# The last pair's stage of a hybrid attention and recurrence layer, laid out anew

**Trace summary.** One profiled execution on the slowest core, in us unless ns is written; L12 is line 12 of the kernel. 1 busy time (PEld: TensorE's weight loads), 2 busy tenths in 40 slices (PEclk: granted clock), 3 DMA queues, 4 the chain that ended last, 5 costly groups with the idle time before them and its releaser, 6 DMA issues. The chain is left out here.

```text
span 1048.2 us, 29801 instructions; the slowest of 8 cores (1036.4 to 1048.2 us)
## 1 busy us (share of the span) xinstructions
PE 956.2 (91%) x11168; PEld 728.0 (69%) x11168; DVE 587.5 (56%) x1002; ACT 479.8 (46%) x751; POOL 274.1 (26%) x688
## 2 busy tenths in 40 slices
PE   7999899999798999999999999997888898879995
PEld 6877668778576676767676767765668676657773
DVE  4111356555253556555555555575763477578885
ACT  4111324433444536263535353544654455557773
POOL 0200100000014555555555655564510000000000
PEclk9999899999899999999999999999989999989999
DMA  8811730100524222222222222245883399579990
GB/s 227 180 41 41 167 80 22 40 21 1 141 54 104 39 48 38 47 39 48 38 46 44 47 47 45 42 106 159 268 270 127 102 325 328 171 240 312 293 318 21
DMA packets 142395, 123.89 MB, mean 118 GB/s; under 512 B 71552, under 2 KB 112272, under 8 KB 142256
## 3 DMA queue, kind: packets, MB, share of 16 engines
q1 hardware_dynamic: 122864, 109.60, 36.1%
q0 software_dynamic: 2064, 6.62, 3.2%
q10 hardware_dynamic: 17328, 5.77, 2.6%
HBM read 115.13 MB, written 6.83 MB: 116 GB/s over the span
## 5 line engine op out<-in xcount | busy, mean ns | idle before, releaser
L276 PE MATMUL PS<-x_high,high 128*128 128x512 f32 x400 | 176.1, 440 | 4.0 <-DVE low L260 3.0
L278 PE MATMUL PS<-x_high,low 128*128 128x512 f32 x400 | 158.2, 396 | 0.0
L277 PE MATMUL PS<-x_low,high 128*128 128x512 f32 x400 | 157.9, 395 | 0.0
L260 DVE TENSOR_TENSOR low<-late_raw,high 128x1024 fp32r<-128x1024 f32 (+1 forms) x105 | 125.6, 1207 | 46.6 <-ACT high L254 44.1
L254 ACT CAST high<-late_raw 128x1024 fp32r<-128x1024 f32 (+1 forms) x105 | 107.3, 1032 | 47.0 <-PE PS L278 43.9
L2120 POOL TENSOR_TENSOR substitution_term<-blocks_inverted,blocks 64x15 f32<-64x15 f32 (+7 forms) x240 | 90.7, 378 | 86.9 <-DMA blocks<-maps_out 54.6
L276 PEld LDWEIGHTS PS<-x_high,high 128*128 128x128 f32 x400 | 75.5, 189 | 49.1 <-issue 31.5
L2122 POOL TENSOR_TENSOR blocks_inverted<-blocks_inverted,substitution_term 64x15 f32<-64x15 f32 (+7 forms) x240 | 87.9, 366 | 34.4
L278 PEld LDWEIGHTS PS<-x_high,low 128*128 128x128 f32 x400 | 75.7, 189 | 17.5
L277 PEld LDWEIGHTS PS<-x_low,high 128*128 128x128 f32 x400 | 76.1, 190 | 9.8
L276 PE MATMUL PS<-high,turned_high 128*128 128x512 f32 (+1 forms) x160 | 65.1, 407 | 9.9 <-DVE low L260 5.2
(11 more groups left out here) (340 smaller groups left out, 2043.9 us busy)
## 6 DMA issues: line engine op xcount, KB each, us to landing
raw<-in_w_in SPq DMA_DIRECT2D x31, 512.0 KB, 4.6
late_raw<-in_w_ffn_in SPq DMA_DIRECT2D x25, 512.0 KB, 6.1
late_raw<-in_w_in SPq DMA_DIRECT2D x16, 512.0 KB, 13.6
late_raw<-in_w_ckv SPq DMA_DIRECT2D x15, 512.0 KB, 11.1
more_raw<-in_w_ffn_in SPq DMA_DIRECT2D x15, 512.0 KB, 6.5
late_raw<-in_w_ffn_out SPq DMA_DIRECT2D x15, 512.0 KB, 7.5
extra_raw<-in_w_in SPq DMA_DIRECT2D x13, 512.0 KB, 6.4
maps_out<-update_maps ACTq DMA_DIRECT2D x32, 128.0 KB, 2.7
```

What stands on the lines that cost most here:

```text
L260: self.nc.vector.tensor_tensor(low, self.view(self.raw, self.raw_of[n], shape), high, ALU.subtract).then_inc(self.lo_out, 1)
L276: mm(out, left[0], right[0], start=start, stop=False, skip_group_check=shared)
L277: mm(out, left[0], right[1], start=False, stop=False, skip_group_check=shared)
L278: return mm(out, left[1], right[0], start=False, stop=stop, skip_group_check=shared)
```

**Timings so far.**

| what | before |
|---|---|
| median of 3 runs | 1054.95 us (1051.36 to 1060.53) |
| the profiled execution, its own time | 1049.78 us |
| its span, slowest core (core 4) | 1048.2 us |
| spans of the 8 cores | 1036.4 to 1048.2 us |
| PE busy | 956.2 us (91%) |
| DVE busy | 587.5 us (56%) |
| ACT busy | 479.8 us (46%) |
| mean granted clock of TensorE, core 4 | 0.975 |

**Task.**

```python
y_da = o.reshape(B, S, DA_V) @ w_da_proj[l]                 # "da"
y = ((y - mu) * lax.rsqrt(var + RW_LNX_EPS)).reshape(B, S, RW_W) * rw_lnx_g[l] + rw_lnx_b[l]
bonus = jnp.sum(r_h * k_h * rw_r_k[l], axis=-1, keepdims=True) * v_h
y = (y + bonus.reshape(B, S, RW_W)).astype(x.dtype)         # output sums, variances, gate
y_rw = (y * g_out) @ w_rw_proj[l]                           # "rw", the output units
gate_a, gate_b = _split_cols(gate_cols, (D, D))             # "gate_a", "gate_b"
mixed = jax.nn.sigmoid(gate_a) * y_da + jax.nn.sigmoid(gate_b) * y_rw
m = _layer_norm(mem, mem_ln_g[l], mem_ln_b[l])
ck, cv = _split_cols(m @ w_ckv[l], (D, D))                  # "ck", "cv"
```

**Patch.**

- The head means, bonus sums, variances and gate of pairs 0 to 3 leave slots 2 and 4 of the last stage and `F_BANK`. They are done in groups 25, 26 and 27, in the two banks of the chain (`CHAIN`), ahead of `grow16`, which then waits for the evictions. The first turn of the memory goes to group 29 in the same way.
- The products begin at slot 2 instead of 5, and the cross keys take slots 27 to 42.
- Each product's two banks are emptied one by one, each by an instruction of 512 columns; the next product waits for each bank separately.
- Four units of the output projection, not two, run in this stage, now in `F_BANK`; `own_stage` puts units of the cross values where units 2 and 3 of it stood, and swaps its banks 0, 1 with 2, 3.
- Some ScalarE and VectorE steps move: among them the copy of the attention output's high part from slot 2, behind the copies of the tokens, to slot 0, ahead of them.

```diff
-        DA_AT, A_AT, B_AT, TURN_AT, CK_AT = 5, 13, 23, (22, 31), (32, 33, 34, ..., 46)
-        RW_AT = 47
+        DA_AT, A_AT, B_AT, TURN_AT, CK_AT, RW_AT = 2, 10, 18, 26, 27, (43, 44, 45, 47)
...
+        SUMS_AT = GROUPS - G - 3
+        MEMORY_AT = GROUPS - 3
...
+            def late_half_free(m, half):
+                if m == 0:
+                    pe.wait_ge(feat_ready, 2 * PAIRS - 1 + half)
+                else:
+                    pe.wait_ge(late_out, 2 * m - 1 + half)
...
                 for half in range(2):
+                    if k == 0:
+                        late_half_free(m_, half)
                     last = product(nc, PS[:, F_BANK[half], :], left, ...)
+                    if k == KT - 1 and half == 0:
+                        last.then_inc(late_mm, 1)
...
             def own_sums():
-                pe.wait_ge(feat_ready, 2 * PAIRS)
                 pe.wait_ge(y_out, PAIRS // 2)
-                mm(PS[:, F_BANK[0], :], m.c(C_HMEAN), y_flat, ...).then_inc(y_mean_mm, 1)
-                mm(PS[:, F_BANK[1], :], m.c(C_HSUM), y_rk, ...).then_inc(y_bonus_mm, 1)
+                mm(PS[:, CHAIN, :], m.c(C_HMEAN), y_flat, ...).then_inc(y_mean_mm, 1)
+                mm(PS[:, CHAIN + 1, :], m.c(C_HSUM), y_rk, ...).then_inc(y_bonus_mm, 1)
...
+            def beside_decay_taken(n):
+                if n == SUMS_AT:
+                    pe.wait_ge(y_centered, 1)
+                    pe.wait_ge(y_bonus_used, 1)
+                elif n == SUMS_AT + 1:
+                    pe.wait_ge(y_rstd, 1)
+                elif n == SUMS_AT + 2:
+                    pe.wait_ge(y_up_out, 1)
+                elif n == MEMORY_AT:
+                    pe.wait_ge(mem_scaled, 1)
...
             def grow16(n):
                 decay_taken(n)
+                beside_decay_taken(n)
...
             def late_step(slot):        # ScalarE
+                if slot == 0:
+                    act.wait_ge(keyed, 2 * PAIRS)
+                    act.wait_ge(y_up_mm, 1)
+                    a.copy(y_gate, PS[:, CHAIN + 1, :]).then_inc(y_up_out, 1)
+                    a.copy(attn_parts[0][:, :, :], m.attn_out[:, :, :]).then_inc(attn_hi, 1)
...
-                    split.wait_used(act, at[name, KT - 1])
-                    a.activation(dst[:, :], features, ACT.Sigmoid).then_inc(gate_out, 1)
+                    for half in range(2):
+                        late_half(1 + which, half)
+                        a.activation((sig, lora)[which][:, halves(half)], features[:, halves(half)],
+                                     ACT.Sigmoid).then_inc(late_out, 1)
...
+                if n == SUMS_AT + 1:
+                    act.wait_ge(y_var_mm, 1)
+                    chain.link(a.activation(y_squares, PS[:, CHAIN, :], ACT.Ln, bias=m.eps[:, 1:2]))
+                    a.activation(y_squares, y_squares, ACT.Exp, scale=-0.5).then_inc(y_rstd, 1)
+                if n == MEMORY_AT:
+                    scale_memory(0)
...
-        self.LATE = [...] + [("rw", 0), ("rw", 1)]
+        self.LATE = [...] + [("rw", k) for k in range(KT // 2)]
...
             # own_stage, TensorE
-            mixed_units(2, 3)
+            cross_values(0, 1)
             pe.wait_ge(squared, 1)
...
-            mixed_units(3, 4)
-            cross_values(0, 1)
+            cross_values(1, 2)
```

More of the change, by code:

```diff
@@ L1118, in late_product, with turn_memory @@
                 for half in range(2):
+                    if k == 0:
+                        late_half_free(m_, half)
                     last = product(nc, PS[:, F_BANK[half], :], left, (wh[:, 0, halves(half)], wl[:, 0, halves(half)]),
                                    k == 0, k == KT - 1)
+                    if k == KT - 1 and half == 0:
+                        last.then_inc(late_mm, 1)
                 last.then_inc(split.used, 1)
-            def turn_memory(part):
+            def turn_memory(part, bank):
                 if part == 0:
                     pe.wait_ge(mem_normed, MT_)
-                pe.wait_ge(gate_out, part + 1)
+                else:
+                    late_half_free(3, 0)
                 for j in range(KT // 2):
+                    if part and j == KT // 4:
+                        late_half_free(3, 1)
                     k = part * KT // 2 + j
                     for t in range(MT_):
-                        last = turn(PS[:, F_BANK[j // 2], (j % 2) * MEM + t * P:(j % 2) * MEM + (t + 1) * P],
+                        last = turn(PS[:, bank + j // 2, (j % 2) * MEM + t * P:(j % 2) * MEM + (t + 1) * P],
                                     mem[:, t, k * P:(k + 1) * P], m.c(C_IDENT))
@@ L1159, in cross_key_unit @@
                     split.ready(pe, n)
[L1160 to L1164, removed]
+                if half == 0 and k == 0:
+                    pe.wait_ge(mem_scaled, 2)
                 if half == 0 and k % (KT // 2) == 0:
@@ L1168, in cross_key_unit @@
                 for f in range(KT // 2):
+                    if half and k == 0 and f % 2 == 0:
+                        pe.wait_ge(ck_out, 1 + f // 2)
                     fs = slice(f * P, (f + 1) * P)
@@ L1172, in cross_key_unit @@
                                    shared=True)
+                    if k == KT - 1 and f == 1:
+                        last.then_inc(late_mm, 1)
                 if k % 2:
@@ L1183, in mixed_unit @@
                 for half in range(2):
-                    last = product(nc, PS[:, FRONT + half, :], (weights.actT[0][:, k, :], weights.actT[1][:, k, :]),
+                    if k == 0:
+                        pe.wait_ge(ck_out, 3 + half)
+                    last = product(nc, PS[:, F_BANK[half], :], (weights.actT[0][:, k, :], weights.actT[1][:, k, :]),
                                    (wh[:, 0, halves(half)], wl[:, 0, halves(half)]), k == 0, False)
@@ L1192, in fill @@
                 if i == PAIRS:
[L1193 to L1204, removed]
+                    if slot == TURN_AT:
+                        turn_memory(1, F_BANK[0])
+                    elif CK_AT <= slot < CK_AT + 2 * KT:
+                        cross_key_unit((slot - CK_AT) // KT, (slot - CK_AT) % KT)
+                    elif slot in RW_AT:
+                        mixed_unit(RW_AT.index(slot))
                     elif slot in LATE_SLOT:
@@ L1461, in group @@
                 next_decay(n)
+                beside_decay(n)
                 fill_slots(0, 1)
@@ L1479, in group @@
                     return
-                fill_slots(4)
+                fill_slots(3, 4)
                 if back:
@@ L1573, in scale_prev_receptance, with late_half @@
                              scale=m.col("mu_r", i)).then_inc(r_scaled, 1)
+            def late_half(m_, half):
+                if half:
+                    split.wait_used(act, at[("da", "gate_a", "gate_b", "ck", "ck")[m_], (KT, KT, KT, KT // 2, KT)[m_] - 1])
+                else:
+                    act.wait_ge(late_mm, m_ + 1)
             def late_step(slot):
@@ L1583, in late_step @@
                     a.activation(mem_rstd[:, t:t + 1], mem_rstd[:, t:t + 1], ACT.Exp, scale=-0.5).then_inc(mem_rstd_out, 1)
[L1584 to L1602, removed]
+                elif slot == 7:
                     act.wait_ge(y_gated, 1)
@@ L1605, in late_step @@
                 elif slot == DA_AT + KT - 1:
-                    split.wait_used(act, at["da", KT - 1])
-                    a.copy(m.attn_out[:, :, :].rearrange("p a n -> p (a n)"), features).then_inc(da_out, 1)
-                elif slot == 19:
+                    for half in range(2):
+                        late_half(0, half)
+                        a.copy(m.attn_out[:, :, :].rearrange("p a n -> p (a n)")[:, halves(half)],
+                               features[:, halves(half)]).then_inc(late_out, 1)
+                elif slot == 16:
@@ L1621, in late_step @@
[L1621 to L1628, removed]
-                elif slot in (TURN_AT[0] + 1, TURN_AT[1] + 1):
-                    part = TURN_AT.index(slot - 1)
+                    which = (A_AT + KT - 1, B_AT + KT - 1).index(slot)
@@ new lines, in late_step @@
+                    for half in range(2):
+                        late_half(1 + which, half)
+                        a.activation((sig, lora)[which][:, halves(half)], features[:, halves(half)],
+                                     ACT.Sigmoid).then_inc(late_out, 1)
+                elif slot == TURN_AT:
+                    scale_memory(1)
+                    a.preload_act_table_set("natural_log_exp_and_others")
+                elif slot in (20, 28):
+                    part = (20, 28).index(slot)
@@ L1631, in late_step @@
                     act.wait_ge(mem_scaled, part + 1)
                     a.copy(weights.memT[0][:, part * KT // 2:(part + 1) * KT // 2, :], mem_scaled_to[part]).then_inc(mem_hi, 1)
+                elif slot in (CK_AT + KT - 1, CK_AT + 2 * KT - 1):
+                    half = (slot - CK_AT) // KT
+                    for bank in range(2):
+                        late_half(3 + half, bank)
```

(59 more changed lines are left out.)

133 lines of the change are left out of this document (60 added, 73 removed).

**After the run.** New time over old: 1.0149, so slower.

| what | before | changed |
|---|---|---|
| median of 7 runs each | 1054.71 us | 1068.8 us (1062.68 to 1076.24) |
| ratio of the runs, 95% interval | | 1.0149 [1.0116, 1.0182] |
| the profiled execution, its own time | 1049.78 us | 1065.38 us |
| its span, slowest core | 1048.2 us (core 4) | 1063.8 us (core 0) |
| mean granted clock of that core | 0.975 | 0.962 |

The change makes the kernel 1.5% slower. The forecast was 1049.0 us within 1041 to 1057, 0.6% faster. In four of the changed kernel's seven runs (1068.8 to 1076.24 us) one pair of cores ran at a mean clock of about 0.94 beside 0.97 on the others, as now and then happens with any kernel here, and so it was, more strongly, in three of four runs taken later (1085.18 to 1131.57 us); the other three and the fourth took 1062.68 to 1065.45 us, nearer to 1.2% than to 1.5% slower.

The account below looks back on a forecast made before the run. TensorE was taken to bound the kernel, with only its waits to be won: 7 + 0.5 - 1.5 = 6 us off 1054.95 us gives 1049.0 us, between 1041 and 1057.

Parts of the forecast that it names:

- Six waits of TensorE: Last pair's stage: the squares' wait, 2.2 us, goes; five eviction waits, 6.5 us, give 5 us back; together 7 us.
- The low clock in the window from 700 us: Around the start of the last pair's stage: clock 0.83 loses 1.7 us; with the sums gone perhaps 0.5 us return.
- New waits ahead of `grow16`: On the chain, groups 25, 26, 27 and 29: each late eviction shows in full, put at 1.5 us together.
- The two output units that move: Output units moved into the last pair's stage: they change their place, not their cost.
- The way to the other side: ScalarE late at the sums' evictions, attention copy holding up the chain at group 27: 1058 us; slower by over 1%: 0.11.

**Why the prediction was wrong.**

The forecast was 6 us faster, 1049.0 us; measured were 1.0149 [1.0116, 1.0182] times the time of before, 1068.8 us. Two costs that the forecast put at nothing made the kernel slower. The larger, and the main cause, is the move of two output units out of the next stage: what took their place there was left with its weight splits behind waits. The second is that the products of the last pair's stage begin three slots sooner than before while their weights are asked for no sooner. In the profiled executions, summed from the start of group 22's solve to the end as medians over the cores (401.7 us before, 414.9 us changed), the first costs 10.3 us and the second 8.2 us; 5.3 us are gained. Each was found by taking it away: with the two units back where they were, the sum was 404.6 us and the kernel took 0.9975 [0.9954, 0.9995] of before; with the products three slots later on top of that, 396.4 us and 0.9901 [0.988, 0.9923]. So with the early products kept and only the units put back, the kernel was as fast as before: without the move of the units nothing would have been lost. A further 5.2 us, forecast by nobody, were gained ahead of group 22.

- *Six waits of TensorE, 8.7 us, would give 7 us back.* Right in kind, somewhat less in size. The wait for the squares, 2.2 us, fell to 0.3, and the five for evictions from 6.5 to 2.8 us, 5.6 us in all. What shows these gains in the kernel's time is the run without the two costs, 1044.28 us. It does not show how much of its 5.3 us comes from emptying each bank on its own, since the sums and one turn stay moved in it. The Trainium skill has such a rule ("Perfetto Trace Analysis", Matmuls: independent groups should rotate through PSUM banks so that the evacuation of one overlaps the next group's matmuls); by that rule, the trace agrees, with 2.8 us of eviction waits after 6.5.
- *The low clock in the window from 700 us gives 0.5 us back.* That window did go from 0.83 to 0.95, but the kernel as a whole ran at 0.962 on its slowest core after 0.975: new gaps made new stretches at 1.2 GHz, at 730 to 750 us (0.68, 0.83) and at 830 to 860 us (0.59, 0.67, 0.71), where before the clock was 1.00.
- *New waits ahead of `grow16` cost 1.5 us, and that is the whole price of the new layout.* The waits were small (0.3 us for the squares' exponent; groups 22 to 27 took 76.7 us after 77.4). But the sooner start of the products stood in the sum at nothing, and that is the first step that failed: nobody had asked where their weights would be. SyncE asks for the last two tiles of the first product and all of the gate's behind its wait for the chain's maps, at 723.04 us after 721.82 us before, so at the same time; the seventh of the first products now needed its tile three slots sooner and waited 5.97 us, and the matmuls behind it took 0.63 us at the low clock in place of 0.39. The stretch between the solves of groups 27 and 29 took 59.3 us after 45.9. Two tiles asked sooner only moved the wait, to 9.5 us before the gate's first product, and left 59.4 us. Six tiles asked sooner brought 52.9 us. Three slots later, with nothing asked sooner, it was 46.4 us. Not all of these 13 us are loss, as the sooner start also does 18 matmuls ahead of this stretch that stood behind it: net, it costs 8.2 us.
- *The two output units that move change their place, not their cost.* This is the second step that failed, and the larger: 10.3 us. The units are 6 matmuls each, about 1.4 us a unit (every third matmul of such a unit begins 0.69 us after the last such); the next stage should have become 2.8 us shorter and became 8.3 us longer (227.2 us, 218.9 before). In their place stood two units of the cross values, of twice as many matmuls, and the split of the second one's weights was left behind ScalarE's wait for the variances: TensorE waited 2.08 and 3.92 us for split tiles and did the first of the two units at 1.2 GHz. Splitting these tiles ahead of the waits, and nothing else, took the stage from 227.2 to 220.2 us and the kernel to 0.9979 [0.9954, 1.0003]; putting the two units back where they were took it to 218.8 us. That it was the last group, thinned to two fillers, that let the clock fall was tried and is out: with a filler in each of its four slots the clock at the stage's entry was 1.00 on all cores, and the stage still took 226.8 us.
- *The way to the other side* was named as ScalarE being late at the sums, three waits of 2.2 us, 1058 us. The side was possible, the mechanism was not this one; it was given 0.11 for slower by over 1%.
- *Missing from the sum:* TensorE's wait for ScalarE's copy of the tokens, 0.9 us once for each pair of heads, 4.4 us between 360 and 640 us, is gone in the changed kernel, where a moved step puts that copy ahead of a table load. The solve of group 22 starts at 638.2 us after 643.4.

The gaps and the clock belong together. In the changed kernel it fell after the gap of 5.97 us (to 0.68 in the window behind). At the start of the next stage it was low on core 0 after three gaps of 0.66, 0.54 and 1.85 us, and stayed low through those of 2.08 and 3.92 us (0.59 to 0.71); where the first of these was 0.38 us and the second gone it was back at 1.00 from 10 us on. The Trainium skill describes this ("TensorE: Matmul & The Clock Gate", HAM oscillation): waits for transfers between bursts of matmuls bring the clock down, so that the next burst starts cold. By that section a late tile costs more than its wait, and the trace agrees: matmuls of the same form took 0.63 and 0.39 us.

What stays open. The costs and gains above give the median core 13.2 - 5.2 = 8.0 us more, as its span has (1053.0 us after 1045.0); the slowest core's grew by 15.6 us. Four of the changed kernel's cores, the slowest among them, waited 1.8 to 4.2 us for an inverse between 346 and 636 us, where the kernel before had at most 0.7 us; why was not tested. Nor was the chain's wait for the inverse in the last pair's stage, 3.1 to 5.9 us after at most 0.8 us: it stayed, at 5.3 to 8.7 us, in the fastest kernel of all. And kernels with the same stretches took 1058.61, 1061.84 and 1065.45 us at different times.

**What to carry to other kernels.**

Before work is moved to an earlier slot, look up when its operands are asked for, and behind which waits that request stands in its queue: a queue that issues transfers in program order holds back every load behind one wait of another matter (here from 715 to 722 us, for one fetch of maps). The same holds for a helper engine's preparation (here the split of weights): when a unit is replaced by another, the preparation has to stand as many units ahead as before. Asking sooner is no free cure where small transfers of a dependent chain share the engines with large ones. And a step that is moved in every pair's program acts in every pair: look for its effect ahead of the place that the change is about.

**What the runs showed of the hardware.**

- Transfers asked for by SyncE slow those of ScalarE. With 3 MB of weight tiles asked for at 713 to 718 us, the store of the maps (128 KB, asked for by ScalarE) took 9.4 us from issue to landing (7.7 to 9.7 us on four cores), and 2.9 us without (medians of two). The Trainium skill has it that transfers of any issuing engine run on the same 16 DMA engines and interleave ("DMA: Bandwidth & Descriptors", Issuing engines are not separate DMA queues); by that, the trace agrees.
- A weight tile of 512 KB took 14.4 us from issue to landing where 16 of them were asked for between 700 and 760 us (the gates' tiles of the changed kernel, median), and 4.9 us (median of three) for the tiles that SyncE asked for ahead of those.
